# Gate rows by way of HBM, and four modulation units at other places of a two-layer diffusion step

## The edit

The gates no longer pass TensorE: VectorE's finished gate columns are stored by GpSimd's DMA queue into a small HBM tensor and read back as rows repeated on all partitions. In the second layer, units 0, 4, 10 and 11 move: 0 behind the first gate product of the dense layer, 4 ahead of the layer's first transposes, 10 and 11 behind the first half of the router, with their transposes at nearby places. The product of v for the first group is broken in two around the second group's transposes, and the ring's order follows.

```diff
@@ plan @@
+        if l:
+            mod(l, 4), modT(l, 4)
         for g in range(G):
             p("v", l, g)
...
-        mod(l, 10)
+        if l == 0:
+            mod(l, 10)
...
-        for g in range(G):
-            p("gbc", l, 0, g, 0), p("gbc", l, 0, g, 1)
...
-        mod(l, 11)
+        if l == 0:
+            mod(l, 11)
...
         if l == 0:
             p("G", 0, 0)
+            u(("wg", 0), ("G", 0, 1))
+            mod(1, 0)
         else:
             p("htok", 0, 0), p("htok", 0, 1)
             p("logits",)
+            mod(1, 10), mod(1, 11)
...
+        gate_dram = nc.dram_tensor("gate_rows", [DEPTH * 2, KD * G, P], F32, kind="Internal").ap()
@@ sync: weight loads @@
             await_product(sp, "mix", DEPTH - 1, 1, 1)
+            await_product(sp, *LAST[[u_ for u_ in UNITS if SLOT[UIDX[u_]] == 0][-1]])
             load_expert_unit(sp, 0, 0, 0)
+            await_product(sp, "mod", 1, 11)
             experts(0)
@@ gpsimd @@
+            def store_gates(l, j):
+                n, c0 = 2 * l + j, 16 + 24 * j
+                pool.wait_ge(gate_cols, n + 1)
+                pool.dma_start(gate_dram[n].rearrange("c p -> p c"),
+                               modT[:, (48 * l + c0) * G:(48 * l + c0 + KD) * G], allow_slow_non_contiguous=True)\
+                    .then_inc(gate_stored, 16)
+
+            def load_gates(l, j, dst):
+                n = 2 * l + j
+                pool.wait_ge(gate_stored, 16 * (n + 1))
+                for g in range(G):
+                    pool.dma_start(dst[:, g * D:(g + 1) * D].rearrange("q (c p) -> q c p", p=P),
+                                   bass.AP(gate_dram.tensor, (n * KD * G + g) * P, [[0, P], [G * P, KD], [1, P]])).then_inc(gate_in, 16)
...
                 load_ln(ln1, l, 0)
+                load_gates(l, 0, gbc1)
...
+            store_gates(1, 1)
+            load_gates(1, 1, gbc2)
             pool.wait_ge(tokens_stored, 16 * (1 + G))
@@ tensor @@
                 if l:
-                    for g in range(G):
-                        pe.wait_ge(x_ready, 2 * G * l - G + g + 1)
-                        turned_x(l, g)
-                for g in range(G):
-                    if l:
-                        copied("hT", l, g, 0), copied("hT", l, g, 1)
-                        pe.wait_ge(h_split, 2 * G * l + g + 1)
-                        token_unit("v", [g])
+                    mod_mm(l, 4)
+                    pe.wait_ge(x_ready, 2 * G * l - G + 1)
+                    turned_x(l, 0)
+                    mod_turn(l, 4, mrow2)
+                    pe.wait_ge(h_split, 2 * G * l + 1)
+                    columns("v", l, {0: ("v", l, 0)}, 512, hm_lo, range(0, 2))
+                    pe.wait_ge(x_ready, 2 * G * l - G + 2)
+                    turned_x(l, 1)
+                    columns("v", l, {0: ("v", l, 0)}, 512, hm_lo, range(2, 4))
+                    pe.wait_ge(h_split, 2 * G * l + 2)
+                    token_unit("v", [1])
...
-                mod_turn(l, 10, mrow)
-                gate_rows(0, diag1, range(G))
+                if l == 0:
+                    mod_turn(l, 10, mrow)
...
                     dense_columns("wg", "G", 0, [0])
+                    mod_mm(1, 0)
                     turned_x2(1)
-                    gate_rows(1, diag2, range(G))
+                    mod_turn(1, 0, mrow2)
...
                     router(0)
+                    mod_mm(1, 10)
+                    mod_mm(1, 11)
                     turned_x2(1)
-                    gate_rows(1, diag2, [0])
+                    mod_turn(1, 10, mrow)
                     copied("h2T", l, 1, 0), copied("h2T", l, 1, 1)
                     router(1)
                     turned_back(1)
-                    gate_rows(1, diag2, [1])
+                    mod_turn(1, 11, mrow)
@@ vector @@
                 else:
-                    low_h(hm_lo, 0)
                     early_lo(DFIRST["v", l] + 2), early_lo(DFIRST["v", l] + 3)
...
                 lo_unit("qb")
+                mod_columns(4, 6, None, sig=gate_cols)
...
-                diagonal(diag1, 16, 0)
                 gated(1)
...
-                    await_copied(dv, "gbc", l, j, g, n)
+                    dv.wait_ge(gate_in, 32 * (2 * l + j + 1))
...
                         block_half(1, gbc2, ("Y", g, 1), g, 1)
+                        if g:
+                            low_h(hm_lo, 0)
                         norm_end(ln2, g, x_ready)
```

More of the change, by code:

```diff
@@ L144, in plan @@
         u(("cva", l), ("cva", l, 1)), u(("cvg", l), ("cvg", l, 1))
-        mod(l, 4)
+        if l == 0:
+            mod(l, 4)
         w_token(l, "vb")
-        modT(l, 4)
+        if l == 0:
+            modT(l, 4)
         w_token(l, "r")
@@ L205, in plan @@
         u(("br", l, 1), ("y", l, 1, 1, 1))
-        modT(l, 10)
-        for g in range(G):
-            p("gbc", l, 0, g, 0), p("gbc", l, 0, g, 1)
+        if l == 0:
+            modT(l, 10)
         for g in range(G):
             p("mT", l, g, 0), p("mT", l, g, 1)
-        mod(l, 11)
+        if l == 0:
+            mod(l, 11)
         p("mix", l, 0, 0)
-        modT(l, 11)
+        if l == 0:
+            modT(l, 11)
         p("mix", l, 0, 1), p("mix", l, 1, 0)
@@ L222, in plan @@
             p("logits",)
+            mod(1, 10), mod(1, 11)
         p("h2T", l, 1, 0), p("h2T", l, 1, 1)
-        p("gbc", l, 1, 0, 0), p("gbc", l, 1, 0, 1)
-        if l:
+        if l == 0:
+            modT(1, 0)
+        else:
+            modT(1, 10)
             p("htok", 1, 0), p("htok", 1, 1)
-        p("gbc", l, 1, 1, 0), p("gbc", l, 1, 1, 1)
+            modT(1, 11)
         if l == 0:
             p("G", 0, 1), p("U", 0, 0), p("U", 0, 1)
-            u(("wg", 0), ("G", 0, 1)), u(("wu", 0), ("U", 0, 1))
+            u(("wu", 0), ("U", 0, 1))
         if l == 0:
@@ L236, in plan @@
                     p("aT", i - 1, 0), p("aT", i - 1, 1)
-                    if i - 1 in EARLY:
+                    if i - 1 in EARLY[1:]:
                         modT(1, i - 1)
-                if i in EARLY:
+                if i in EARLY[1:]:
                     mod(1, i)
@@ L261 @@
 for _i, _u in enumerate(UNITS):
-    if _u in (("wg", 0), ("v", 1)):
+    if _u in (("wg", 0), ("mod", 1, 4)):
         _first = _i
-    SLOT.append((_i - _first + (("v", 1) in UNITS[:_i + 1])) % (XRING if ("wg", 0) in UNITS[:_i + 1] and ("v", 1) not in UNITS[:_i + 1] else RING))
+    SLOT.append((_i - _first + (("mod", 1, 4) in UNITS[:_i + 1])) % (XRING if ("wg", 0) in UNITS[:_i + 1] and ("mod", 1, 4) not in UNITS[:_i + 1] else RING))
     _same = [_j for _j in range(_i) if SLOT[_j] == SLOT[_i]]
@@ L413, in build @@
         attT = cum
-        diag1 = arena[:, 10240:12288]
-        gbc1 = pg[:, 0:2048]
+        gbc1 = arena[:, 10240:12288]
         ln1 = arena[:, 8192:10240]
         mtmp = pg[:, 2048:4096]
-        diag2 = arena[:, 6144:8192]
         mrow2 = arena[:, 17408:17920]
@@ L499, in build @@
             sem(n) for n in ("conv_summed", "P_arg", "P_exp", "P_ready", "m_ready", "var_ready", "std_ready"))
-        diag_ready, gate_arg, gate_exp, mask_ready, sel_ready, flag_ready, y_ready, y_sum = (
-            sem(n) for n in ("diag_ready", "gate_arg", "gate_exp", "mask_ready", "sel_ready", "flag_ready", "y_ready", "y_sum"))
+        gate_arg, gate_exp, mask_ready, sel_ready, flag_ready, y_ready, y_sum = (
+            sem(n) for n in ("gate_arg", "gate_exp", "mask_ready", "sel_ready", "flag_ready", "y_ready", "y_sum"))
         tokens_stored, rows_in = sem("tokens_stored"), sem("rows_in")
+        gate_cols, gate_stored, gate_in = sem("gate_cols"), sem("gate_stored"), sem("gate_in")
         scattered, gate_col, sums_zeroed = sem("scattered"), sem("gate_col"), sem("sums_zeroed")
@@ L741, in _ @@
                 pool.dma_start(new_v[0, l].rearrange("t h d -> t (h d)"), vb[:, 0:512]).then_inc(kv_stored, 16)
+                store_gates(l, 0)
                 await_copied(pool, "kv", l, 0, 0)
@@ L754, in _ @@
                     load_router()
+                if l == 0:
+                    store_gates(l, 1)
                 await_product(pool, "h2T", l, 1, 1)
                 pool.wait_ge(kv_stored, 32 * (l + 1))
+                if l == 0:
+                    load_gates(l, 1, gbc2)
                 load_ln(ln2, l, 1)
@@ L882, in split_mm, with columns @@
                 return [mm(o_, lo, w_hi[:, n], start=False, stop=stop) for o_, n in pairs]
-            def columns(kind, i, names, fn, rest):
-                outs_ = {g: claim(*n) for g, n in names.items()}
-                for q in range(4):
+            def columns(kind, i, names, fn, rest, qs=range(4)):
+                outs_ = {g: claim(*n) if 0 in qs else bank(n) for g, n in names.items()}
+                for q in qs:
                     j = DFIRST[kind, i] + q
@@ L933, in _ @@
                 features("cva", l), features("cvg", l)
-                mod_mm(l, 4)
+                if l == 0:
+                    mod_mm(l, 4)
                 token_unit("vb", range(G))
```

(50 more changed lines are left out.)

## The program it belongs to

```python
mod = jax.nn.silu(cond) @ lp['w_mod'] + lp['b_mod']
sh1, sc1, g1, sh2, sc2, g2 = jnp.split(mod[:, None, :], 6, -1)
h = x * (1 + sc1) + sh1
mix, kb, vb, s = _mixer(h, lp, latent, ctx_k, ctx_v, s0)
x = _ln(DN_ALPHA * x + g1 * mix, lp['ln_g'][0], lp['ln_b'][0])
h = x * (1 + sc2) + sh2
x = _ln(DN_ALPHA * x + g2 * ffn(h), lp['ln_g'][1], lp['ln_b'][1])
```

## Baseline

| | before |
|---|---|
| median of three runs | 1905.85 us |
| the profiled execution, and its span | 1905.3 us, 1903.3 us |
| TensorE busy, VectorE busy, ScalarE busy | 96%, 74%, 57% of the span |
| one modulation unit on TensorE: product (line 867), transposes (line 844) | 1.85 us, 0.44 us |
| TensorE waits for the norm (line 844 for VectorE line 1811) | 11.3 us in three places: 2.0 us at 559.87, 6.4 us at 567.37, 2.9 us at 886.00 |
| ScalarE's copies of the softmax transposes end, the values' product starts (second layer) | 826.19, 827.19 us |
| weight traffic between 525 and 575 us, at its fastest | about 410 GB/s |

### Its profile

The page is one execution under the profiler, slowest core; times in us unless marked ns, Lnnn a source line. Parts: engine busy times, 40 slices in busy tenths (PEclk is TensorE's granted clock), DMA queues, the critical chain, the costliest instruction groups (busy, mean ns, idle before and its releaser), DMA issues.

```text
span 1903.3 us, 23900 instructions
## 1 busy us (share of the span) xinstructions
PE 1833.3 (96%) x8937; PEld 1386.4 (73%) x8937; DVE 1400.5 (74%) x1428; ACT 1088.5 (57%) x1031; POOL 39.3 (2%) x64
## 2 busy tenths in 40 slices
PE   4999999999989999998999999999999999999995
PEld 1885554577868855545888888888888888888884
DVE  1585953644565859535898988989989889898897
ACT  2452331444444523313777777777777777777773
POOL 1000010000000000100000000000000000000000
PEclk8999999999989999999999999999999999999998
DMA  9755444576656554434899999999999999999993
GB/s 353 266 209 207 177 139 160 196 256 209 222 199 222 208 207 177 139 133 177 313 380 354 378 366 358 380 365 366 364 362 380 364 363 373 354 380 368 359 378 126
DMA packets 232608, 536.97 MB, mean 282 GB/s; under 512 B 8022, under 2 KB 10638, under 8 KB 232544
## 3 DMA queue, kind: packets, MB, share of 16 engines
q1 hardware_dynamic: 227024, 520.78, 75.2%
q0 software_dynamic: 4640, 15.05, 2.3%
q10 hardware_dynamic: 880, 0.27, 0.1%
HBM read 532.39 MB, written 3.67 MB: 282 GB/s over the span
## 4 chain that ended last, share of the span: by engine, by line
PE 95%; DVE 2%; DMA 1%; SPq 1%; issue 1%; ACT 0%; POOL 0%; DVEq 0%; POOLq 0%; ACTq 0%
PE ps L880 20%; PE ps L881 20%; PE ps L882 20%; PE ps L810 16%; PE ps L867 2%; PE ps L844 2%; PE ps L831 2%; PE ps L833 2%; PE ps L834 2%; PE ps L1311 1%; DMA ring<-in_w_mod 1%; PE ps L1136 1%; PE ps L989 1%; SPq L641 0%; PE ps L1294 0%
## 5 line engine op out<-in xcount | busy, mean ns | idle before, releaser
L2319 DVE TENSOR_TENSOR arena_r<-ring,arena_r 128x2048 fp32r<-128x2048 f32 x224 | 512.6, 2292 | 75.1 <-ACT arena_r L1455 73.0
L1455 ACT ACTIVATE arena_r<-ring 128x2048 fp32r<-128x2048 f32 x225 | 431.2, 1916 | 74.9 <-PE ps L882 74.9
L880 PE MATMUL ps<-arena_r 128*128 128x512 f32 x1128 | 445.1, 395 | 8.2 <-DVE arena_r L1819 6.4
L881 PE MATMUL ps<-arena_r 128*128 128x512 f32 x1128 | 439.2, 389 | 0.0
L882 PE MATMUL ps<-arena_r 128*128 128x512 f32 x1128 | 362.8, 389 | 0.0
L2319 DVE TENSOR_TENSOR ring_r<-ring,ring_r 128x2048 fp32r<-128x2048 f32 x113 | 259.0, 2292 | 34.4 <-ACT ring_r L1455 34.0
L880 PEld LDWEIGHTS ps<-arena_r 128*128 128x128 f32 x1128 | 212.9, 189 | 52.5 <-issue 8.3
L882 PEld LDWEIGHTS ps<-arena_r 128*128 128x128 f32 x1128 | 212.7, 189 | 44.6
L881 PEld LDWEIGHTS ps<-arena_r 128*128 128x128 f32 x1128 | 212.9, 189 | 41.7
L1455 ACT ACTIVATE ring_r<-ring 128x2048 fp32r<-128x2048 f32 x113 | 216.6, 1916 | 40.0 <-PE ps L882 40.0
L880 PE MATMUL ps<-ring_r,arena_r 128*128 128x512 f32 (+1 forms) x592 | 231.6, 391 | 2.4 <-DVE arena_r L2314 1.7
(11 more groups left out here) (246 smaller groups left out, 1830.8 us busy)
## 6 DMA issues: line engine op xcount, KB each, us to landing
ring<-in_moe_w_gate SPq DMA_DIRECT2D x113, 1024.0 KB, 5.2
ring<-in_moe_w_up SPq DMA_DIRECT2D x113, 1024.0 KB, 7.4
ring<-in_moe_w_down SPq DMA_DIRECT2D x112, 1024.0 KB, 6.4
ring<-in_w_in SPq DMA_DIRECT2D x28, 2048.0 KB, 8.1
ring<-in_w_mod SPq DMA_DIRECT2D x24, 2048.0 KB, 8.8
ring<-in_ffd_w_gate SPq DMA_DIRECT2D x5, 2048.0 KB, 13.4
ring<-in_ffd_w_up SPq DMA_DIRECT2D x5, 2048.0 KB, 7.8
ring<-in_ffd_w_down SPq DMA_DIRECT2D x5, 2048.0 KB, 7.7
```

The costliest lines, as they stand in the source:

```text
L880: mm(o_, hi, w_hi[:, n], start=start, stop=False)
L881: mm(o_, hi, w_lo[:, n], start=False, stop=False)
L1455: act_(e_part(j)[0], raw_part(j), ACT.Copy).then_inc(part_hi, 1)
L2319: V.tensor_tensor(w_lo, raw_part(j), w_hi.bitcast(F32), ALU.subtract).then_inc(part_lo, 1)
```

## Forecast, written ahead of the run

TensorE, busy 96% of the span, was taken to bound the kernel. Gains of 2.2 + 1.4 + 0.4 + 0.9 + 0.4 + 1.1 + 0.6 = 7.0 us gave 1898.8 us, range 1895.5 to 1902.5.

## Timing with the edit

The kernel now needs 0.87% more time.

The kernel got slower: 1922.68 us (median of four runs, 1922.05 to 1922.98) against 1905.9 us for the kernel before on the same chip, a ratio of 1.0087 with a 95% interval of 1.0074 to 1.0099. That is 16.8 us more, where 7.0 us less had been forecast. The profiled execution took 1922.58 us.

What follows compares the result with a forecast made beforehand.

Steps and rivals of the forecast that it cites:

- The last gate: First expert's start: last megabyte of gate rows in 512-byte pieces could hold the weight ring up 10.5 us; slower 0.04, end 1911 us.
- Unit 4: Second layer's start: its 2.3 us fill a 2.0 us TensorE wait, ScalarE's splits start 1.7 us late; net 0.6 us won.
- The end of the first mixer: First layer, before the output projection, modulation unit 11 staying ahead of it: 1.4 us won.
- The end of the second mixer: Second layer's mixer: 2.2 us from an earlier projection start, about 0.9 us before the attention values, 0.4 us of transposes.
- the earlier output product: Second layer's mixer end: output projection starts near 849.3 instead of 851.50, modulation unit 11's product included; 2.2 us won.
- ahead of the attention values: Second layer's mixer: moving modulation units 10 and 11 away frees about 0.9 us before the attention values.
- 0.4 us of transposes: Second layer's mixer: moving modulation units 10 and 11 away also frees 0.4 us of their transposes.
- Unit 0 and the start of the dense layer: Before the dense layer: wait for split h2 stays, modulation unit 0's 1.85 us come back, only 0.44 us of transposes won.
- The router: Router: two products (3.7 us) enter a 2.9 us wait, 2.36 us of gate products become 0.44, transposes shorten; 1.1 us net.
- the first one: Whole kernel: the change is worth only what leaves TensorE's queue where nothing else ends last; 7.0 us in all.

## Looking back

### Why the prediction was wrong

It said 1898.8 us, 1895.5 to 1902.5; the kernel took 1922.68.

The main cause is that moving four modulation units took work off TensorE's queue at the price of two new waits, each longer than the 7.0 us that were to be won. The first is the last gate's trip through HBM. With its store and read left out the kernel takes 1912.25 us, 1.0032 of the kernel before instead of 1.0087: 10.5 us. The second is unit 4 ahead of the second layer's first transposes. With that alone put back, it takes 1913.38 us, 1.0039: 9.1 us. With units 4, 10 and 11 of the second layer all put back it takes 1907.22 us, 1.0001 of the kernel before.

- **The last gate (not in the sum; named as the strongest way to a slower end).** Moving units 10 and 11 behind the first half of the router also moves the moment at which their gate can leave for HBM: VectorE makes its columns at 911.77 us, as the first expert starts and its first refill of the weight ring is about to be asked for. The prediction saw the megabyte of rows there and priced it, at 10.5 us, but gave a slower end 4% and left it out of the sum. The size was right by luck: the rows did take about 10.2 us to land, but the weights moved beside them, at 292 GB/s together, so they cost only about 5 us; the other 5.5 us come from the store, 8 KB in 4-byte pieces, which it hadn't considered. With the store alone the kernel takes 1917.83 us (1.0061), and the queues move 16 GB/s while it is in flight, where they move 208 without it.
- **Unit 4 ("Net 0.6 us" won).** That the v weights come later was seen, but as 1.7 us for ScalarE's splits, which is a landing 5.8 us after the issue (548.00 plus 1.7, against 543.94). It took 7.84 us, near the median of 8.1 us that the page of the kernel before gives for these loads, and VectorE's norm starts 3.6 us later against the dense layer. That the product fits TensorE's wait was wrong: it was read from the length of the idle time alone. A product also needs a PSUM bank to be written to (here it waited 6.4 us for it), and the one it gets in rotation is the one that VectorE reads as the second group's norm begins, just when the transposes should have started. With the bank claimed earlier the kernel takes 1918.72 us (1.0059), with the v weights first in the ring 1918.42 us (1.0063): about 5 us each. Whether the two are all of unit 4's loss isn't shown; VectorE's changed order there was not tried alone.
- **The end of the first mixer (1.4 us won).** Right: 1.4 us between the chains.
- **The end of the second mixer (2.2 us for the earlier output product, 0.9 us ahead of the attention values, 0.4 us of transposes).** The second term measured 0.87 us, and the 0.4 us between the output products went as forecast. The first measured 1.4 us, and was then given back: TensorE waited 2.0 and 1.2 us there, the mean granted clock of the 10 us window was 0.68 instead of 1.00, and the output products themselves took 2.1 us longer. With unit 4 put back the same products ran at full clock, so this loss isn't certain.
- **Unit 0 and the start of the dense layer (0.4 us won).** It measured a loss of 0.8 us, and of 0.6 to 2.0 us over the seven traces of the change and its variants, which are the same program there. The wait for the second group's split h2 (the dense layer's input in high and low parts) and the delay by unit 0 came as forecast. What the prediction left out is that the 3.43 us of gate products had kept TensorE busy: without them it idles for 3.7 us, and its first products come 0.43 us apart where they were 0.23 us apart before.
- **The router (1.1 us won).** It measured 0.1 us up to the first expert, and a loss of 1.6 us in four of the five other traces with units 10 and 11 there. Two products of 3.57 us stand ahead of the transposes, and those run in 1.04 instead of 1.97 us, both as the prediction had it. But the second half of the router waits 1.3 us, and what follows it up to the expert takes longer than before, some of it at a granted clock of 0.50. With units 10 and 11 back and the gate products gone, the router's stretch is 2.0 us longer than before, since that second half runs in 3.55 us instead of 1.69.

So the step that failed is the first one, that the change is worth what leaves TensorE's queue wherever TensorE isn't about to wait: it was checked against the waits of the kernel before, and not against what the moved work itself has to wait for (a bank, a place in the ring, and a transfer that starts only when it is done). Two terms carry most of the error: unit 4, +0.6 us that measured -9.1, and the last gate's trip, left at nothing, that measured -10.5.

What remains open: no run kept units 10 and 11 in their new place with the last gate and unit 4 both mended. If the two losses add, 19.6 us, the rest of the change is worth 2.8 us by this estimate, and with unit 4 put back the trace stood 2.8 us ahead of the kernel before at the first expert. Nor was it tried what the store costs in longer pieces, or earlier: ScalarE had copied the last transposes out 11.6 us before VectorE made the columns, though between 904 and 908 us the queues moved 411 GB/s, which an earlier store would have met.

### What to carry to other kernels

Before moving a unit into an engine's idle time, list all that it takes with it: its PSUM bank in rotation and who reads that last, its place in the weight ring and what is pushed back by it, and what can start only behind it. A store in 4-byte pieces is to be priced by its landing time (10 us here for 8 KB), and put where no weight load is in flight. Work that fills a wait isn't free to remove either: it may be what keeps TensorE's clock up for the products behind it, as ahead of the dense layer here.

### What the runs showed of the hardware

- An 8 KB store of 4-byte pieces took 10.6 us to land at the first expert and 9.8 us in the first layer, where nothing else was in flight: it takes that long by itself. While it was in flight, all queues together moved 16 to 19 GB/s, with weight loads waiting, where 208 GB/s moved without it.
- An idle time of 3.7 us on TensorE was followed by products 0.43 us apart for about 3 us, at a granted clock of 0.50 between 370 and 372 us, and then 0.23 us apart. Before the change a gap of 0.7 us at the same place was followed by products 0.23 us apart at once, at 1.00. Timeline of the kernel after:

```profile
369.13 0.77 PE L915 MATMUL ps<-ring_r,arena_r 128*128 128x512 f32 x1 [3.73 <-issue]
...
370.12 0.63 PE L917 MATMUL ps<-ring_r,arena_r 128*128 128x512 f32 x1
370.55 0.63 PE L915 MATMUL ps<-ring_r,arena_r 128*128 128x512 f32 x1
...
373.00 0.39 PE L916 MATMUL ps<-ring_r,arena_r 128*128 128x512 f32 x1
373.23 0.39 PE L917 MATMUL ps<-ring_r,arena_r 128*128 128x512 f32 x1
```
